# A decoder layer on one core: work reordered at seven places between TensorE's stages

**Trace summary.** One profiled execution on the slowest core, in us unless ns is written; L12 is line 12 of the kernel. 1 busy time (PEld: TensorE's weight loads), 2 busy tenths in 40 slices (PEclk: granted clock), 3 DMA queues, 4 the chain that ended last, 5 costly groups with the idle time before them and its releaser, 6 DMA issues.

```text
span 1406.7 us, 29109 instructions
## 1 busy us (share of the span) xinstructions
PE 1370.5 (97%) x11358; PEld 1296.3 (92%) x11358; DVE 837.2 (60%) x1401; ACT 569.8 (41%) x845; POOL 104.9 (7%) x250
## 2 busy tenths in 40 slices
PE   5999999999999999999999999999999999999996
PEld 4989898899788888999999999999999999999995
DVE  2475556568866468565576444665665544766655
ACT  3532222254643326543444333444444333444443
POOL 1000000004221000010010000110110000101000
PEclk8999999999999999999999999999999999999997
DMA  9999988875788988775545545445455554454541
GB/s 372 373 338 386 344 335 318 332 283 176 283 289 326 351 303 318 285 294 195 187 149 180 164 163 165 164 142 185 151 160 173 163 163 163 149 179 164 171 137 68
DMA packets 89907, 324.94 MB, mean 231 GB/s; under 512 B 10653, under 2 KB 10653, under 8 KB 89440
## 3 DMA queue, kind: packets, MB, share of 16 engines
q1 hardware_dynamic: 82512, 297.34, 59.5%
q0 software_dynamic: 6880, 24.10, 5.0%
q10 hardware_dynamic: 432, 2.33, 0.4%
HBM read 318.05 MB, written 5.67 MB: 230 GB/s over the span
## 4 chain that ended last, share of the span: by engine, by line
PE 92%; DVE 3%; DMA 3%; ACT 1%; issue 1%; SPq 0%; DVEq 0%; ACTq 0%
PE ps L449 28%; PE ps L450 27%; PE ps L451 27%; PE ps L465 5%; DMA raw<-w_in 2%; DMA ada<-w_ada 1%; PE ps L780 1%; DVE wL L1393 1%; PE ps L648 0%; PE ps L677 0%; PE ps L698 0%; ACT wH L1003 0%; PE ps L478 0%; SPq L922 0%; DVE proj L1500 0%
## 5 line engine op out<-in xcount | busy, mean ns | idle before, releaser
L1393 DVE TENSOR_TENSOR wL<-raw,wH 128x1024 fp32r<-128x1024 f32 x372 | 450.0, 1219 | 364.0 <-ACT wH L1003 361.7
L1003 ACT ACTIVATE wH<-raw 128x1024 fp32r<-128x1024 f32 x372 | 389.4, 1053 | 590.3 <-PE ps L451 562.7
L449 PE MATMUL ps<-hL,wH 128*128 128x288 f32 x2016 | 603.4, 299 | 4.1 <-DVE hL L1563 2.3
L450 PE MATMUL ps<-hH,wL 128*128 128x288 f32 x2016 | 601.4, 298 | 0.0
L451 PE MATMUL ps<-hH,wH 128*128 128x288 f32 x2016 | 600.0, 298 | 0.0
L449 PEld LDWEIGHTS ps<-hL,wH 128*128 128x128 f32 x2016 | 381.6, 189 | 18.9 <-issue 12.3
L450 PEld LDWEIGHTS ps<-hH,wL 128*128 128x128 f32 x2016 | 380.5, 189 | 0.5 <-issue 0.5
L451 PEld LDWEIGHTS ps<-hH,wH 128*128 128x128 f32 x2016 | 379.8, 188 | 0.0
L449 PE MATMUL ps<-ffL,wH 128*128 128x288 f32 x688 | 204.6, 297 | 0.0
L450 PE MATMUL ps<-ffH,wL 128*128 128x288 f32 x688 | 203.2, 295 | 0.0
L451 PE MATMUL ps<-ffH,wH 128*128 128x288 f32 x688 | 202.6, 294 | 0.0
(11 more groups left out here) (248 smaller groups left out, 989.9 us busy)
## 6 DMA issues: line engine op xcount, KB each, us to landing
raw<-w_up SPq DMA_DIRECT2D x168, 512.0 KB, 3.5
ada<-w_ada SPq DMA_DIRECT2D x112, 512.0 KB, 6.1
raw<-w_down SPq DMA_DIRECT2D x83, 512.0 KB, 3.5
raw<-w_in SPq DMA_DIRECT2D x80, 512.0 KB, 7.4
adaX<-w_ada SPq DMA_DIRECT2D x40, 512.0 KB, 5.5
adaY<-w_ada SPq DMA_DIRECT2D x40, 512.0 KB, 7.5
raw<-w_out SPq DMA_DIRECT2D x32, 512.0 KB, 5.8
KV<-keys POOLq DMA_DIRECT2D x16, 512.0 KB, 5.7
```

The costliest lines, as they stand in the source:

```text
L449: nc.tensor.matmul(out, wH[:, w:w + P], rhs_lo(kk), start=start, stop=False)
L450: nc.tensor.matmul(out, wL[:, w:w + P], rhs_hi(kk), start=False, stop=False)
L1003: nc.scalar.activation(wH[:, o:o + cols], raw[:, o:o + cols], ACT.Copy).then_inc(hi_done, 1)
L1393: vec_tt(wL[:, o:o + cols], raw[:, o:o + cols], wH[:, o:o + cols].bitcast(F32), ALU.subtract).then_inc(split_done, 1)
```

**Old kernel.**

| what | value |
|---|---|
| time, median of 3 runs (lowest to highest) | 1409.47 us (1406.61 to 1415.09) |
| profiled execution: its time, its span | 1408.39 us, 1406.7 us |
| TensorE busy | 1370.5 us (97%) |
| VectorE busy | 837.2 us (60%) |
| ScalarE busy | 569.8 us (41%) |
| chain that ended last | PE 92%, DVE 3%, DMA 3%, ACT 1%, issue 1% |
| granted TensorE clock, mean | 0.99 |

**Reference program.**

```python
mod = jnp.dot(jax.nn.silu(c), p['w_ada']) + p['b_ada']
shift1, scale1, gate1, shift2, scale2, gate2 = jnp.split(mod[:, None, :], 6, axis=-1)
h = x * (1 + scale1) + shift1
proj = jnp.dot(h, p['w_in'])
q, k, v, u_a, v_a = jnp.split(proj, [W_B, 2 * W_B, 3 * W_B, 3 * W_B + W_A], axis=-1)
...
attn = moba_attention(q, k_all, v_all, pos0, p['rel_bias'])
u_a = jax.nn.gelu(u_a)
v_a = layer_norm(jax.nn.gelu(v_a), p['ln_sgu_g'], p['ln_sgu_b'])
gm = chunk_spatial_gate(u_a.reshape(groups), v_a.reshape(groups), p['w_s'], p['b_s']).reshape(n, t, W_A)
mixed = jnp.concatenate([rms_norm(gm, p['norm_a_g']), rms_norm(attn, p['norm_b_g'])], axis=-1)
x = layer_norm(ALPHA * x + gate1 * jnp.dot(mixed, p['w_out']), p['ln1_g'], p['ln1_b'])
h = x * (1 + scale2) + shift2
up = jnp.dot(h, p['w_up'])
full = jnp.concatenate([past_up.astype(up.dtype), up], axis=1)
conv = p['b_conv'] + sum(full[:, i:i + t] * p['w_conv'][i] for i in range(CONV_W))
a, b = jnp.split(conv, 2, axis=-1)
ff = jnp.dot(jax.nn.silu(a) * b, p['w_down'])
y = layer_norm(ALPHA * x + gate2 * ff, p['ln2_g'], p['ln2_b'])
```

**Patch.** Seven places change. (1) In the input projection, ScalarE evicts slab 1 before it splits slab 4, and TensorE takes the first slab tile by tile of the contraction (`by_k`). (2) `gate_bias(0)` comes one step earlier. (3) In head 1's step VectorE does `probabilities(0)` before `logits(1)`, and `new_logits` before the low tiles. (4) `accumulate_out(5)` comes before `out_step(11)`. (5) The sum of the samples' squares is multiplied inside output slab 15, and the samples' norm weight is applied before the root is known. (6) Eleven conditioning slabs, not twelve, stand in the gap before the up projection, and the first two tiles of its input are prepared singly, with the first up slab taken by k. (7) In the tail all three row scalings come first, three tiles are scaled ahead instead of two, and the stores' order changes.

```diff
 def products(...):
-                for t in range(n):
-                    for kk in range(ktiles):
+                order = [(t, kk) for kk in range(ktiles) for t in range(n)] if by_k else [(t, kk) for t in range(n) for kk in range(ktiles)]
+                for t, kk in order:
...
+                    if between is not None:
+                        between(t, kk)
...
 # TensorE
-            out_slab(15)
-            sum_squares("sum s", 4, 4, [RRb[:, SEQ:ROWS]], SEQ, ROWS)
+            def sample_sum(t, kk):
+                if t == 1 and kk == 2:
+                    sum_squares("sum s", 4, 4, [RRb[:, SEQ:ROWS]], SEQ, ROWS)
+            out_slab(15, between=sample_sum)
...
             spread_rows(0)
-            for k in range(8, 12):
+            for k in range(8, 11):
                 ada_next(a + k)
...
                 if j == 0:
-                    for k in range(12, 16):
+                    for k in range(11, 16):
                         ada_next(a + k)
...
 # SyncE, the stores at the end
-            for c in range(8):
+            for c in (0, 1, 2, 3, 4, 6, 5, 7):
...
 # ScalarE
             for i in range(IN_N + 1):
-                hi_ahead(0, 0, i)
+                if i != 1:
+                    hi_ahead(0, 0, i)
...  # evictions of slab i
+                if i == 1:
+                    hi_ahead(0, 0, i)
...
+            for k in range(2):
+                act.wait_ge(xn_ready, k + 1)
+                h2_of(k).then_inc(h2_prompt, 1)
+                act.wait_ge(h2_prompt, k + 1)
+                act.wait_ge(h2_32, k + 1)
+                nc.scalar.activation(tile(hH, k), tile(H2, k), ACT.Copy).then_inc(h2H, 1)
...
-            scale_last(0)
-            scale_last(1)
+            for r in range(3):
+                scale_last(r)
...
                 if k % 2:
                     y.then_inc(w_ready, 1)
-                if k == 1:
-                    scale_last(2)
...
 # VectorE
-                if i == 51:
+                if i == 50:
                     gate_bias(0)
...
             for h in range(1, HEADS):
-                logits(h)
-                probabilities(h - 1)
                 if h == 1:
+                    probabilities(0)
+                    logits(1)
+                    new_logits()
                     for k in range(4, 8):
                         mix_lo_at(k)
-                    new_logits()
+                else:
+                    logits(h)
+                    probabilities(h - 1)
...
-            out_step(11)
             own_probabilities(5)
             accumulate_out(5)
+            out_step(11)
...
-            out_step(15)
             dve.wait_ge(sq_part, HEADS + 1)
...
+            released(dve, "OT")
+            m = tiles(proj, 0, 8, SEQ, ROWS)
+            steps.link(vec_tt(m, m, spread(vec[:, V_NB:V_NB + 1], [1, 8], [0, SAMP]), ALU.mult))
+            out_step(15)
+            invert_root(1, "sum s", SEQ)
+            norm_samples(1).then_inc(m_ready, 1)
             accumulate_out(7)
-            invert_root(1, "sum s", SEQ)
-            m = tiles(proj, 0, 8, SEQ, ROWS)
-            steps.link(norm_samples(1))
-            vec_tt(m, m, spread(vec[:, V_NB:V_NB + 1], [1, 8], [0, SAMP]), ALU.mult).then_inc(m_ready, 1)
...
+            first_shift(0)
+            first_samples(0)
+            first_shift(1)
+            first_lo(0)
+            first_samples(1)
+            scaled(0, 1)
+            first_lo(1)
+            shifted(1)
...
-            scaled(1, 0)
-            scaled(1, 1)
+            for c in range(3):
+                scaled(1, c)
```

More of the change, by code:

```diff
@@ L435, in _, with products @@
         def _(pe):
-            def products(s, i, rhs_hi, rhs_lo, banks, first, last, ktiles=2, taking=None, arriving=None):
+            def products(s, i, rhs_hi, rhs_lo, banks, first, last, ktiles=2, taking=None, arriving=None, by_k=False, between=None):
                 pe.wait_ge(split_done, s + 1)
                 n = len(banks)
-                for t in range(n):
-                    for kk in range(ktiles):
[L442 to L455, removed]
@@ new lines, in products @@
+                order = [(t, kk) for kk in range(ktiles) for t in range(n)] if by_k else [(t, kk) for t in range(n) for kk in range(ktiles)]
+                for t, kk in order:
+                    w = (i % RING) * SLAB + (kk * n + t) * P
+                    start, stop = first and kk == 0, last and kk == ktiles - 1
+                    if start:
+                        taking(t)
+                    if arriving is not None and t == 0:
+                        arriving(kk)
+                    if between is not None:
+                        between(t, kk)
+                    out = ps[:, banks[t], 0:ROWS]
+                    nc.tensor.matmul(out, wH[:, w:w + P], rhs_lo(kk), start=start, stop=False)
+                    nc.tensor.matmul(out, wL[:, w:w + P], rhs_hi(kk), start=False, stop=False)
+                    mm = nc.tensor.matmul(out, wH[:, w:w + P], rhs_hi(kk), start=False, stop=stop)
+                    if kk == ktiles - 1 and t == n - 1:
+                        mm.then_inc(used, 1)
+                    elif stop:
+                        mm.then_inc(tile_done, 1)
@@ L590, in _ @@
                 products(i, i, lambda kk: tile(hH, (k + kk) % H_SLOTS), lambda kk: tile(hL, (k + kk) % H_SLOTS), banks, half == 0, half == nk // 2 - 1,
-                         taking=lambda t: take(pe, ("in", c, 4 * g + t), banks[t]), arriving=arriving)
+                         taking=lambda t: take(pe, ("in", c, 4 * g + t), banks[t]), arriving=arriving, by_k=i == 0)
                 bursts_after(i)
@@ L679, in attend, with out_slab @@
                                       start=False, stop=True), ("PV", h))
-            def out_slab(n):
+            def out_slab(n, between=None):
                 g, j = divmod(n, 2)
@@ L686, in out_slab @@
                 products(S_OUT + n, n, lambda kk: mix_hi(4 * j + kk), lambda kk: mix_lo(4 * j + kk), OUT_BANKS, j == 0, j == 1, ktiles=4,
-                         taking=lambda t: take(pe, ("out a", g, t), OUT_BANKS[t]))
+                         taking=lambda t: take(pe, ("out a", g, t), OUT_BANKS[t]), between=between)
             def past_values(n):
@@ L846, in up_group @@
                 for j in range(n):
-                    pe.wait_ge(h2_ready, (j * deep + deep - 1) // 2 + 1)
+                    opening = behind is not None and j == 0
+                    if not opening:
+                        pe.wait_ge(h2_ready, (j * deep + deep - 1) // 2 + 2)
                     products(s + j, i0 + j, lambda kk: tile(hH, deep * j + kk), lambda kk: tile(hL, deep * j + kk),
-                             banks, j == 0, j == n - 1, ktiles=deep, taking=lambda t: take(pe, (job, banks[t]), banks[t], it, per))
+                             banks, j == 0, j == n - 1, ktiles=deep, taking=lambda t: take(pe, (job, banks[t]), banks[t], it, per),
+                             arriving=(lambda kk: pe.wait_ge(h2_ready, kk + 1)) if opening else None, by_k=opening)
                     if behind is not None:
@@ L1258, in _, with h2_of @@
             deviation(0)
-            for c in range(8):
-                act.wait_ge(xn_ready, c + 1)
-                if c >= 2:
[L1262 to L1267, removed]
+            def h2_of(k):
+                s, o = (SC2 + k) * MODS, (SH2 + k) * MODS
+                return nc.scalar.activation(tile(H2, k % 4, 0, SEQ), tile(xT, k, 0, SEQ), ACT.Identity,
+                                            scale=modT[:, s:s + 1], bias=modT[:, o:o + 1])
+            for k in range(2):
[4 more added lines that the diff above has]
+                nc.scalar.activation(tile(hH, k), tile(H2, k), ACT.Copy).then_inc(h2H, 1)
+            for c in range(1, 8):
+                act.wait_ge(xn_ready, c + 2)
+                if c >= 2:
+                    act.wait_ge(h2_ready, c)
+                for t in range(2):
+                    y = h2_of(2 * c + t)
                 y.then_inc(h2_prompt, 1)
-                act.wait_ge(h2_prompt, c + 1)
-                act.wait_ge(h2_32, c + 1)
+                act.wait_ge(h2_prompt, c + 2)
+                act.wait_ge(h2_32, c + 2)
                 nc.scalar.activation(tiles(hH, 2 * c, 2), tiles(H2, 2 * (c % 2), 2), ACT.Copy).then_inc(h2H, 1)
@@ L1865, in _, with first_shift, first_samples, first_lo @@
             normalise(0)
-            centred(0)
-            for c in range(8):
+            scaled(0, 0)
+            spread_mean = filled(dve, ("ln", 0, 1))[:, 0:ROWS]
+            def first_shift(k):
+                vec_tt(tile(xT, k), tile(xT, k), spread_mean, ALU.add).then_inc(xn_ready, 1)
+            def first_samples(k):
+                dve.wait_ge(xn_ready, k + 1)
+                x, samples = by_seq(tiles(xT, k, 1, SEQ, ROWS), 1), by_seq(tiles(H2, k, 1, SEQ, ROWS), 1)
+                steps.link(vec_tt(samples, x, mods(SC2 + k, 1)[1], ALU.mult))
```

(22 more changed lines are left out.)

**Outcome.** Run time went down by 0.51%.

The changed kernel took 1400.77 us (median of 8 runs, 1397.20 to 1402.52) against 1407.58 us (median of 8, 1405.76 to 1415.09): a ratio of 0.9949, 95% interval 0.9934 to 0.9963, or about 6.8 us less by the medians. The profiled execution took 1399.0 us, with a span of 1397.3 us.

A forecast was written before the change was run, and what follows sets the result against it. TensorE, busy for 97% of the span, was taken as the bound. Five waits gave 5.7 us, the gap 1.3, the tail 0.7 and 0.3: 8.0, less 1.0, makes 7.0, or 1402.5 us, between 1398.5 and 1408.

The forecast's parts named there:

- The third slab: Input projection: with slab 1's evictions ahead of the fifth slab's split, TensorE's stall for a bank goes, 1.8 us.
- The samples' norm: Before the up projection: 1.2 us for mix plus about 0.3 for its sum, now inside the last slab, 1.5 us.
- the gate bias: Gate bias taken one step earlier: a single wait of TensorE goes, 0.9 us.
- the accumulation ahead of the next output slab's step: Output projection: accumulation done ahead of the split, so a single wait of TensorE goes, 0.8 us.
- The first head's probabilities: Attention: first probabilities computed ahead of the second logits, so a single wait of TensorE goes, 0.7 us.
- The gap before the up projection: One conditioning slab fewer and tiles done singly, at about half each, bring both sides earlier, 1.3 us.
- The tail: End of kernel: third row scaling moved ahead gives about 0.7 us, the store order about 0.3.
- The 1.0 us given back to a saturated weight stream: At the start and around 530 us, a TensorE running ahead may meet a transfer: 1.0 us deducted.
- the feared way to slower: Fifth slab's split behind four evictions and moved conditioning slabs make later weights late, giving 1418 us; slower had chance 0.04.

**Why the prediction was right, and where its terms were off.**

The forecast was 1402.5 us, 1398.5 to 1408, with even chances of faster by over 0.5% and of no more than that. Measured were 1400.77 us and a ratio of 0.9949, at that very edge; its interval, 0.9934 to 0.9963, takes in both sides. The drop was put at 7.0 us from 1409.47, and measured as 6.8 from 1407.58, the median of the kernel before over more runs.

The main cause is what the forecast named: TensorE, busy for 97% of the span, no longer stands at five places ahead of the up projection. With those five parts alone the kernel took 1403.97 us against 1408.91 (ratio 0.9961, 0.9948 to 0.9974); with only the gap before the up projection and the tail changed it took 1408.29 (0.9992, 0.9982 to 1.0002). The two ratios multiply to 0.9953, beside 0.9949 for the whole. What each of the five gives is read from the lead of like instructions in the traces; only the first was also put back by itself. Each wait removed ahead of a stream of matmuls moved what came later by most of its own length. The Trainium skill, "Perfetto Trace Analysis", section "Optimization Strategy", advises just this: find the gaps between the slices of the limiting engine and what ends them. The trace agrees, and adds that a removed wait is worth less where another stands close behind it: a wait of 0.73 us went and 0.59 was gained.

- The third slab, which stood for a bank whose eviction ScalarE had queued behind a split whose bytes were on the way, was put at 1.8 us. It gave 1.34 in the profiled pair, because in that execution TensorE's half-rate stretch at the start (products 0.24 us apart, not 0.13) ended 5.60 us behind the first product and not 4.17. Over three kernels of either order it is 2.29 us by the means. The term read the stall alone: in the old order the stall ends when the transfer has landed, however fast TensorE was, so it was 1.8, 2.5 and 2.0 us in three executions.
- The samples' norm, weighted before its root is known and summed inside the last output slab, was put at 1.5 and gave 1.46; the gate bias, one step earlier, at 0.9 and gave 1.02; the accumulation ahead of the next output slab's step at 0.8 and gave 0.85.
- The first head's probabilities, taken ahead of the second head's logits, were put at 0.7 and gave 0.59. The wait of 0.73 went, but the product with the values behind it, which had stood 1.17 us, now stands 1.46: ScalarE copies the turned probabilities only behind the second head's exponentials, and their logits now come later.
- The gap before the up projection was put at 1.3 us and gave 0.39. This is the step that failed. The first up product did start 1.08 earlier, though a single tile's low part took 0.46 us against 0.76 for the pair, more than the half that was counted; what was left out is that the twelfth conditioning slab still has to be multiplied, now behind the first up slab, and that the last of them then waits 0.20 us for its bytes. With twelve slabs kept in the gap the first product came 1.02 us later and the first gating only 0.24 later.
- The tail was put at 1.0, with the row scalings first and another order of the stores, and gave 0.79 (0.83 with gap and tail alone); its two parts weren't run apart.
- The 1.0 us given back to a saturated weight stream was not seen as such, nor was the feared way to slower, weights late for several slabs in a row: TensorE's weight loads waited 2.9 us in all for low parts of weight slabs, and 3.5 before. The short gap, 0.9 under its term, took the place of that 1.0, so the sum came out close partly by luck. The measured parts are 1.34 + 1.02 + 0.59 + 0.85 + 1.46 + 0.39 + 0.79 = 6.44 us, beside 6.8 by the medians and 7.0 forecast.

The profiled spans differ by 9.4 us, more than the medians. The other 2.96 us are the pace of TensorE in two stretches whose work the change leaves alone. One is the second of the three loops of the up projection, 1.71 us, where one pass took 25.60 us instead of 25.81; with the five parts and the old tail it took 25.81 again. The other is the last norm's 12 spread matmuls, 1.25 us: they ran at a granted clock of 0.50 in the kernel before, and the clock fell only 1.6 us behind their start in the changed one. With the five parts and the old tail they took 2.04 us, and with gap and tail alone 2.99.

**What to carry to other kernels.**

Where one engine is busy nearly all the time, list its single waits, and for each one ask what stood in the queue of the engine that ended it; a reorder that brings that operation forward is worth about the wait, less the next wait behind it. Work moved out of a gap is not gone: subtract its own duration, and what it waits for in its new place, from the earlier start. Line up the same instruction in both traces and read the lead step by step, since the difference of two spans also holds what belongs to the executions.

**What the runs showed of the hardware.**

One pass of 192 matmuls of 288 columns in the three loops of the up projection took 25.60 or 25.81 us, 133.3 or 134.4 ns each, steady for a whole loop and with a granted clock of 1.00 at either pace. In six profiled executions, each of another kernel, the first loop always ran at the faster pace in its last four passes, and the third at the slower. The second ran at the slower pace in five and at the faster in one, the changed kernel's; that alone is 1.7 us. What sets it is open.

The half-rate stretch at the start (products 0.24 us apart, at a granted clock of 0.50 in the kernel before) ended 2.96 to 5.60 us behind the first product in six executions with the same work ahead of it. In the tail TensorE stood 0.94 us, ran for 0.9, and stood 1.89 in all six; the 12 matmuls that spread the last norm's rows then took 2.04 to 3.50 us. The clock had fallen to 0.50 before they started where they took 3.50, and fell 1.6 us behind their start where they took 2.24. The Trainium skill, "TensorE: Matmul & The Clock Gate", section "What's actually happening", says that the point at which the clock rises differs between runs of one kernel; the six executions, of kernels alike up to there, agree.

Waits of 3.5 us for cached values appeared in one execution (twelve conditioning slabs kept in the gap) and of 1.7 us in another (the first part put back). Both have the earlier accumulation; two others that have it did not wait, nor did the two without it. Behind the longest wait, 3.3 us, the granted clock was 0.50 from 437.1 to 443.8 us. TensorE's lead alone doesn't bring these waits about: with the five parts alone it came to the first of these products earliest, at 407.64 us, and did not wait, while the execution that waited 1.7 us came there at 410.68. What does is open.
